# Head rotations on VectorE instead of GpSimd, and another order within the units of two attentions

## The chip, the cores and the metric

The kernel runs on one core of a Trainium2 chip. The time is the device time of one execution in microseconds, as a median of three runs. A core has five instruction queues that run beside each other and wait for each other only by semaphores: TensorE (PE; its weight loads are shown apart as PEld), VectorE (DVE), ScalarE (ACT), GpSimd (POOL) and SyncE (SP, which issues the loads from memory). Each queue runs in its own written order: an instruction that waits holds up all behind it.

## What is computed

Two transformer blocks on a sequence of 512 tokens of width 1024. The first is an RWKV layer and a differential attention layer with their MLPs; the second mixes a state space layer (SSD) with a latent attention (MLA), then attends to a memory of 256 rows, then a convolutional feed-forward. The change concerns two of these parts:

```python
# latent attention, 16 heads, 512 queries in blocks of 128
q = (rmsnorm_2(q_lat, q_norm_w) @ w_q_up).reshape(b, s, 16, 64 + 32)
q_nope, q_rope = jnp.split(q, [64], axis=-1)
q_rope = apply_rope_2(q_rope, cos, sin)       # t1*cos - t2*sin, t1*sin + t2*cos
sc = (einsum(qn, k_nope) + einsum(qr, k_rope)) * scale, masked
p = softmax(sc);  out = p @ v

# memory attention, 4 heads of width 256, 256 keys
p = softmax((q @ k.T) * 256 ** -0.5);  out = p @ v
```

## The kernel before

All activations lie with the feature on the partition and the token along the row. Weights come in slabs of 128 x 4096 float32, in halves of 2048 columns, and each is split into two float16 parts: ACT makes the high part (L419, helper `split_hi_part`), then DVE the low part (L439, `split_lo_part`). A projection with such weights is three float16 matmuls for each 128 rows of depth (L397 to L402).

**Latent attention.** Work is cut in 64 units n = 4 hd + i, one for each head hd (0 to 15) and block i of 128 queries (i = 0 to 3). Unit n has (i + 1) x 128 keys. PE, ACT and DVE each run a loop over n, written out by hand, and one unit passes through them so:

- PE `mla_scores` (L1194, L1196): scores and mask in a PSUM bank. For i = 0 it first waits for the semaphore `qrope`: the head's query must be rotated.
- DVE `unit_max` (L2326, L2327): row maximum and its negative scaled (`mx2`).
- ACT `unit_exp` (L1780): exponential and row sum (`ex2`), reading the sum back with a second operation.
- PE `turn_pe` (L1287): transposes the probabilities, one for each 128 keys. ACT `unit_turn` (L1786) copies them out (`turned`). DVE `unit_sum` (L2331) takes the reciprocal of the sum (`rsum`).
- PE `values_pe` (L1299): probabilities by values. It waits for `turned` and for `out_read` of the unit before. ACT `mla_out` (L1794) scales and copies the result (`out_read`).

Iteration n of the loops handles several units at a time: scores, maximum and exponential of unit n+3, turn of n+1, values and output of n. Between these stand pieces for heads to come: the query projection of head hd+2 (`query_up`, nine matmuls L402; ACT's `query_act`, L452, copies it and tells `qh`), the key projection of two heads (`key_up`, six matmuls), the turning of a finished pair of heads (`pair_out` L1204, `pair_act` L1774, `pair_dve` L2342), and in seven iterations, listed in `SPLITS`, half a weight slab. The rotation of a head's query is three operations of 32 x 512 float32: on POOL, L2752 to L2754, which waits for `qh` and tells `qrope`. POOL has nothing else to do by then. The query buffer `qh` has two places, for even and odd heads.

**Memory attention.** Units 64 to 79, each with 256 keys, run in the same manner (L1257 scores, L1287 turns, L1304 values on PE; L1780, L1786, L1801 on ACT). Here DVE divides before the turn: `unit_norm` (L2335 reciprocal, L2336 multiplication, which tells `prob`), and PE's turn waits for `prob`.

In the lists below `dve_step` and `act_step` are an engine's waits for its own last instruction, and `acc_full` and `acc_free` say that PE has filled a PSUM bank and that its reader is done.

## Time and profile before

| | |
|---|---|
| median of three runs | 3076.91 us (3075.47 to 3079.32) |
| the profiled execution | 3076.91 us, span 3075.1 us |
| PE busy | 2684.3 us, 87% |
| DVE busy | 1487.9 us, 48% |
| ACT busy | 1088.8 us, 35% |
| POOL busy | 374.0 us, 12% |
| mean granted clock of PE | 0.893 of full |

The span is the time from the first to the last instruction of the core in that execution. Busy time says how long an engine had something in work, not that this work set the end. In a list by time, each row is start, duration, engine, line, operation and operands, and in brackets how long the engine stood idle before it and who released it. The granted clock of PE is 1.00 at 2.4 GHz and 0.50 at 1.2 GHz; a value between them is the mean over a stretch that has both. The latent attention runs from 2210 to 2397 us, the memory attention from 2612 to 2651.

### The profile page before, as it was taken

The page shows a single profiled execution, that of the slowest core. Times are in us where ns is not written, and L with a number is a line of the kernel's source. Part 1 is how long each engine was busy: PE and PEld are TensorE (multiplying, and loading weights), DVE is VectorE, ACT ScalarE, POOL GpSimd, SP SyncE. Part 2 cuts the span into 40 slices and gives each one's busy share as a digit, 9 for nine tenths or more (in the row PEclk, how much of TensorE's full clock was granted, in tenths as well). Part 3 has the DMA queues.
Part 4 walks back from the last instruction along what each step waited for, and adds up shares of the span by engine and source line. Part 5 has one row for each costly group of instructions (what it writes and reads, how often), then busy time and mean ns, then how long its engine had stood idle before and what let it go on. Part 6 is the DMA issues. An engine that isn't in the chain of part 4 may idle for free. (4 is left out here: it accounts for less than half of the span.)

```text
span 3075.1 us, 45047 instructions
## 1 busy us (share of the span) xinstructions
PE 2684.3 (87%) x17880; PEld 1933.1 (63%) x17888; DVE 1487.9 (48%) x2441; ACT 1088.8 (35%) x2032; POOL 374.0 (12%) x576
## 2 busy tenths in 40 slices
PE   6849998689999799876999999777888789989998
PEld 5727887478888666645644475355655477764445
DVE  4464333566433634445654256334434153568853
ACT  3323333243232433433322334311366244443322
POOL 0032221230022400004101230000133000000000
PEclk9959998789999899968999999855688799999999
DMA  4200000013222201100232222200011024023222
GB/s 153 103 1 1 1 2 1 1 56 121 99 98 77 76 21 42 55 28 11 102 110 96 96 83 110 76 1 1 14 35 42 14 110 161 5 83 110 101 77 83
DMA packets 29393, 189.02 MB, mean 61 GB/s; under 512 B 3136, under 2 KB 5440, under 8 KB 8192
## 3 DMA queue, kind: packets, MB, share of 16 engines
q1 hardware_dynamic: 28672, 184.29, 16.5%
q8 instruction: 142, 2.33, 0.3%
q10 hardware_dynamic: 512, 1.85, 0.2%
q14 instruction: 67, 0.55, 0.1%
HBM read 184.03 MB, written 2.10 MB: 61 GB/s over the span
## 5 line engine op out<-in xcount | busy, mean ns | idle before, releaser
L439 DVE SCALAR_TENSOR_TENSOR wsp<-raw_w,wsp 128x2048 f16<-128x2048 f32 (+2 forms) x180 | 399.6, 2220 | 261.8 <-ACT wsp L419 254.2
L402 PE MATMUL ps<-hn,wsp 128*128 128x512 f16 x1968 | 428.1, 381 | 4.4 <-DVEq L239 4.4
L397 PE MATMUL ps<-hn,wsp 128*128 128x256 f16 (+1 forms) x2976 | 358.6, 284 | 45.4 <-DVEq L239 15.2
L419 ACT ACTIVATE wsp<-raw_w 128x2048 f16<-128x2048 f32 (+2 forms) x180 | 327.0, 1816 | 118.2 <-PE ps L400 48.2
L397 PEld LDWEIGHTS ps<-hn,wsp 128*128 128x128 f16 x2976 | 299.9, 102 | 101.4 <-POOL hn L862 16.6
L402 PE MATMUL ps<-big,wsp 128*128 128x512 f16 (+1 forms) x1740 | 345.6, 360 | 5.8 <-DVE big L390 4.2
L400 PE MATMUL ps<-hn,wsp 128*128 128x264 f16 x2880 | 340.9, 283 | 7.3 <-DVE hn L688 7.3
L402 PEld LDWEIGHTS ps<-hn,wsp 128*128 128x128 f16 x1968 | 193.1, 98 | 238.5 <-DVEq L239 4.7
L400 PEld LDWEIGHTS ps<-hn,wsp 128*128 128x128 f16 x2880 | 288.3, 100 | 56.3 <-issue 7.5
L402 PEld LDWEIGHTS ps<-big,wsp 128*128 128x128 f16 x1740 | 172.3, 100 | 170.2 <-issue 10.7
L397 PE MATMUL ps<-big,wsp 128*128 128x256 f16 (+1 forms) x1800 | 210.5, 280 | 21.0 <-DVEq L239 15.1
L397 PEld LDWEIGHTS ps<-big,wsp 128*128 128x128 f16 x1800 | 179.0, 100 | 50.7 <-ACT wk L452 15.2
L452 ACT ACTIVATE big<-ps 128x256 f32<-128x256 f32 (+3 forms) x142 | 69.3, 488 | 325.8 <-PE ps L400 158.3
L452 ACT ACTIVATE wk<-ps 128x512 f32<-128x512 f32 (+2 forms) x122 | 63.5, 520 | 286.3 <-PE ps L402 209.1
L761 POOL TENSOR_TENSOR wk<-wk 128x264 f32<-128x264 f32 (+3 forms) x138 | 138.3, 1002 | 205.6 <-ACT wk L741 196.8
L400 PE MATMUL ps<-big,wsp 128*128 128x264 f16 x1152 | 129.8, 276 | 0.0
L400 PEld LDWEIGHTS ps<-big,wsp 128*128 128x128 f16 x1152 | 112.7, 98 | 16.9
L759 POOL COPY wk<-wk 128x264 f32<-128x264 f32 (+3 forms) x18 | 8.6, 476 | 805.0 <-ACT wk L741 803.7
L462 PE MATMUL ps<-wk,cst 128*128 128x264 f32 x48 | 25.4, 684 | 79.6 <-DVE wk L2501 30.6
L1651 ACT ACTIVATE wk<-ps 128x528 f32<-128x528 f32 (+1 forms) x48 | 29.0, 604 | 172.5 <-PE ps L400 89.4
L2606 DVE TENSOR_REDUCE wk<-ps 128x1 f32<-128x144 f32 (+3 forms) x64 | 32.5, 508 | 115.3 <-PE ps L1499 113.3
L2326 DVE TENSOR_REDUCE wk<-ps 128x1 f32<-128x128 f32 (+2 forms) x80 | 38.2, 478 | 88.2 <-PE ps L1196 71.0
(366 smaller groups left out, 3627.6 us busy)
## 6 DMA issues: line engine op xcount, KB each, us to landing
raw_w<-slabs SPq DMA_DIRECT2D x162, 1024.0 KB, 4.9
raw_w<-slabs SPq DMA_DIRECT2D x10, 512.0 KB, 5.4
raw_w<-slabs SPq DMA_DIRECT2D x8, 384.0 KB, 4.8
h<-xin SPq DMA_DIRECT2D x1, 2112.0 KB, 7.8
out<-hn SPq DMA_DIRECT2D x8, 256.0 KB, 2.4
big<-memx ACTq DMA_DIRECT2D x1, 1024.0 KB, 4.7
sml<-small SPq DMA_DIRECT2D x1, 768.0 KB, 10.7
cst<-consts SPq DMA_DIRECT2D x1, 738.0 KB, 9.0
```

Source lines behind the costliest of these rows:

```text
L397: mm = L.eng.matmul(ps[:rows, b, 0:T // 2], lhsT, rhs[:, z, :], start=first, stop=last)
L400: mm = L.eng.matmul(ps[:rows, b + i, 0:T // 2], lhsT, rhs[:, i, :], start=first, stop=last)
L402: mm = L.eng.matmul(two(ps[:rows, b, 0:T]), lhsT, rhs, start=first, stop=last)
L419: L.fin(L.eng.activation(wsp[:, n % NW, 0, lo:hi], raw_w[:, q % 2, 0:hi - lo], ACT.Copy, scale=WSCALE), "hi")
L439: L.fin(L.eng.scalar_tensor_tensor(wsp[:, n % NW, 1, lo:hi], raw_w[:, q % 2, 0:hi - lo], WSCALE, wsp[:, n % NW, 0, lo:hi], ALU.mult, ALU.s ...
L452: return L.eng.activation(dst, src, ACT.Copy, scale=1.0 / WSCALE)
L462: m = L.eng.matmul(ps[:rows, b + z, 0:T0 // 2], lhsT, rhs[:, z * (T0 // 2):(z + 1) * (T0 // 2)], start=start, stop=stop)
L759: L.fin(L.eng.tensor_copy(acc[:, cols], src), name)
L761: L.fin(L.eng.tensor_tensor(acc[:, cols], acc[:, cols], src, ALU.add), name)
L1651: L.fin(act.activation(halves(sq[:, m % 2, 0:T], T), bank(b, T), ACT.Relu, scale=1.0 / WSCALE), "acc_free")
L2326: L.step(dve.tensor_reduce(stm[:, n % 4, 2:3], ps[:, b, 0:keys], AX, ALU.max))
L2606: L.step(dve.tensor_reduce(stt[:, n % 2, 4 + c:5 + c], flat[:, lo:hi], AX, ALU.max))
```

## The change

The rotation moves from POOL to DVE (`head_dve`), at i = 3 of every head. The query projection moves from i = 1 to i = 3 on PE and ACT, and the pair's turning from i = 3 to i = 1. In both attentions, ACT does the exponential of n+3 ahead of the turn's copy and of the output, and DVE the maximum of n+3 ahead of the reciprocal (or norm) of n+1. The seven places of weight splits and of `slabs_up`, which takes two new slabs into use, follow the query projections.

```diff
--- before.py
+++ after.py
@@ -325,7 +325,7 @@
         freed = {}
         sub_full = []
         pair_full = []
-        SPLITS = (20, 22, 23, 52, 53, 55, 57)
+        SPLITS = (20, 24, 25, 51, 52, 56, 57)
         units_at = []
 
         four = []
@@ -1224,14 +1224,14 @@
                     turn_pe(L, n + 1, (n + 1) % 4 + 1)
                 pe.wait_ge(sem("vm"), (0 if hd < 8 else 4) + i + 1)
                 values_pe(L, n, i + 1, None)
-                if n == 25:
+                if n == 26:
                     slabs_up()
-                if i == 3 and hd % 2 == 0 and hd:
+                if i == 1 and hd % 2 == 0 and hd:
                     pair_out(hd // 2 - 1)
-                if i == 1 and hd + 2 < 16:
-                    query_up(hd + 2)
                 if i == 2 and hd % 2 == 0 and hd + 2 < 16:
                     key_up(hd + 2)
+                if i == 3 and hd + 2 < 16:
+                    query_up(hd + 2)
                 if 28 <= n < 32:
                     values_up(n - 28)
             pair_out(7)
@@ -1811,17 +1811,17 @@
             unit_turn(0, 1)
             for n in range(64):
                 hd, i = n // 4, n % 4
+                if n + 3 < 64:
+                    unit_exp(n + 3, ((n + 3) % 4 + 1) * P, MLA_QK ** -0.5)
                 if n + 1 < 64:
                     unit_turn(n + 1, (n + 1) % 4 + 1)
                 mla_out(n)
-                if n + 3 < 64:
-                    unit_exp(n + 3, ((n + 3) % 4 + 1) * P, MLA_QK ** -0.5)
-                if i == 3 and hd % 2 == 0 and hd:
+                if i == 1 and hd % 2 == 0 and hd:
                     pair_act(hd // 2 - 1)
-                if i == 1 and hd + 2 < 16:
-                    query_act(hd + 2)
                 if i == 2 and hd % 2 == 0 and hd + 2 < 16:
                     key_act(hd + 2)
+                if i == 3 and hd + 2 < 16:
+                    query_act(hd + 2)
                 if 28 <= n < 32:
                     values_act(1, n - 28)
                 if n in SPLITS:
@@ -1883,11 +1883,11 @@
             unit_turn(64, 2)
             for n in range(64, 80):
                 hd, i = (n - 64) // 4, n % 4
+                if n + 3 < 80:
+                    unit_exp(n + 3, MEM, 1.0 / 16.0)
                 if n + 1 < 80:
                     unit_turn(n + 1, 2)
                 unit_out(n, [(hn[:, 2 * hd + x, i * P:(i + 1) * P], x) for x in range(2)])
-                if n + 3 < 80:
-                    unit_exp(n + 3, MEM, 1.0 / 16.0)
             for m in range(8):
                 late_unit_act(L, cnt, m, 0)
             for m in range(8):
@@ -2322,6 +2322,13 @@
             norm_few(24, 3, lambda j: V("mla_q_norm_w_2", j), "lat")
             norm_few(27, 2, lambda j: V("mla_kv_norm_w_2", j), "lat")
 
+            def head_dve(hd):
+                L.take("qh")
+                q = qh[R, hd % 2, :]
+                L.step(tt(t, qh[96:P, hd % 2, :], trig[96:P, :], ALU.mult))
+                L.step(tt(q, q, trig[R, :], ALU.mult))
+                L.fin(tt(q, q, t, ALU.add), "qrope")
+
             def unit_max(n, keys, scale, b):
                 L.step(dve.tensor_reduce(stm[:, n % 4, 2:3], ps[:, b, 0:keys], AX, ALU.max))
                 L.fin(ts(stm[:, n % 4, 0:1], stm[:, n % 4, 2:3], -scale, None, ALU.mult), "mx2")
@@ -2343,17 +2350,21 @@
                 L.tell("mix2")
 
             sq_ = MLA_QK ** -0.5
+            head_dve(0)
+            head_dve(1)
             for n in range(3):
                 unit_max(n, (n + 1) * P, sq_, acc_next())
             unit_sum(0)
             for n in range(64):
                 hd, i = n // 4, n % 4
+                if n + 3 < 64:
+                    unit_max(n + 3, ((n + 3) % 4 + 1) * P, sq_, acc_next())
                 if n + 1 < 64:
                     unit_sum(n + 1)
-                if n + 3 < 64:
-                    unit_max(n + 3, ((n + 3) % 4 + 1) * P, sq_, acc_next())
-                if i == 3 and hd % 2 == 0 and hd:
+                if i == 1 and hd % 2 == 0 and hd:
                     pair_dve(hd // 2 - 1)
+                if i == 3 and hd + 2 < 16:
+                    head_dve(hd + 2)
                 if n in SPLITS:
                     split_lo_part(L, dcnt)
             pair_dve(7)
@@ -2389,10 +2400,10 @@
                 unit_max(n, MEM, 1.0 / 16, acc_next())
             unit_norm(64, MEM)
             for n in range(64, 80):
+                if n + 3 < 80:
+                    unit_max(n + 3, MEM, 1.0 / 16, acc_next())
                 if n + 1 < 80:
                     unit_norm(n + 1, MEM)
-                if n + 3 < 80:
-                    unit_max(n + 3, MEM, 1.0 / 16, acc_next())
             dve.wait_ge(sem("out_read"), 80)
             for j in range(8):
                 L.step(dve.tensor_copy(sc[:, j % 2, 0:SEQ], n2(j)))
@@ -2743,16 +2754,6 @@
             post_adds(L, pcnt, SEQ, [(7, 1)])
             halves_pool(SEQ, 1, n2, n2, 56)
 
-            R = slice(64, 96)
-            t = sc[R, 0, 0:SEQ]
-            L.take("krope")
-            for hd in range(16):
-                q = qh[R, hd % 2, :]
-                L.take("qh")
-                L.step(pool.tensor_tensor(t, qh[96:P, hd % 2, :], trig[96:P, :], ALU.mult))
-                L.step(pool.tensor_tensor(q, q, trig[R, :], ALU.mult))
-                L.fin(pool.tensor_tensor(q, q, t, ALU.add), "qrope")
-
 
 def kernel(**inputs):
     import concourse.bacc as bacc
```

DVE in latent attention, where L2326 and L2327 are the maximum, L2331 the reciprocal and L2342 the pair. Before, i = 3 with a finished pair, and the next i = 0:

```order
L2331 RECIPROCAL wk<-wk 128x1 [waits ex2,mx2]
L2326 TENSOR_REDUCE wk<-ps 128x1 [waits acc_full,rsum]
L2327 TENSOR_SCALAR wk<-wk 128x1 [waits dve_step]
L2342 TENSOR_TENSOR big<-ps,big 128x2x256 [waits st_full,pair_hi,mx2]
L2331 RECIPROCAL wk<-wk 128x1 [waits st_free,ex2]
L2326 TENSOR_REDUCE wk<-ps 128x1 [waits acc_full,rsum]
L2327 TENSOR_SCALAR wk<-wk 128x1 [waits dve_step]
L2331 RECIPROCAL wk<-wk 128x1 [waits ex2,mx2]
```

After, from the last two instructions of one head's i = 3 (with `head_dve`, L2328 to L2330; the maximum is L2333 and L2334 here, the reciprocal L2338, the pair L2349) over i = 0 and 1 of the next, and the finished pair:

```order
L2334 TENSOR_SCALAR wk<-wk 128x1 [waits dve_step]
L2338 RECIPROCAL wk<-wk 128x1 [waits ex2,mx2]
L2328 TENSOR_TENSOR wk<-wk 32x512 [waits qh,rsum]
L2329 TENSOR_TENSOR wk<-wk 32x512 [waits dve_step]
L2330 TENSOR_TENSOR wk<-wk 32x512 [waits dve_step]
L2333 TENSOR_REDUCE wk<-ps 128x1 [waits acc_full,qrope]
L2334 TENSOR_SCALAR wk<-wk 128x1 [waits dve_step]
L2338 RECIPROCAL wk<-wk 128x1 [waits ex2,mx2]
L2333 TENSOR_REDUCE wk<-ps 128x1 [waits acc_full,rsum]
L2334 TENSOR_SCALAR wk<-wk 128x1 [waits dve_step]
L2338 RECIPROCAL wk<-wk 128x1 [waits ex2,mx2]
L2349 TENSOR_TENSOR big<-ps,big 128x2x256 [waits st_full,pair_hi,rsum]
```

The rotation, which waits for `qh`, now stands between the reciprocal of one iteration and the maximum of the next.

ACT in latent attention, where L1780 is the exponential, L1786 the turn's copy, L1794 the output and L452 with 128x512 the query's copy. Before, iterations i = 0, 1 (with the query) and 2:

```order
L1780 ACTIVATE wk<-ps,wk 128x512 [waits mx2,out_read]
L1786 COPY wk<-ps 128x384 [waits acc_free,pT]
L1794 ACTIVATE wk<-ps,wk 128x64 [waits rsum,pv2,turned]
L1780 ACTIVATE wk<-ps,wk 128x128 [waits mx2,out_read]
L452 ACTIVATE wk<-ps 128x512 [waits acc_free,acc_full]
L1786 COPY wk<-ps 128x512 [waits acc_free,pT]
L1794 ACTIVATE wk<-ps,wk 128x64 [waits rsum,pv2,turned]
L1780 ACTIVATE wk<-ps,wk 128x256 [waits mx2,out_read]
```

After, iterations i = 3 (with the query), 0 and 1:

```order
L1780 ACTIVATE wk<-ps,wk 128x384 [waits acc_free,mx2]
L1786 COPY wk<-ps 128x128 [waits acc_free,pT]
L1794 ACTIVATE wk<-ps,wk 128x64 [waits rsum,pv2,turned]
L452 ACTIVATE wk<-ps 128x512 [waits acc_full,out_read]
L1780 ACTIVATE wk<-ps,wk 128x512 [waits acc_free,mx2]
L1786 COPY wk<-ps 128x256 [waits acc_free,pT]
L1794 ACTIVATE wk<-ps,wk 128x64 [waits rsum,pv2,turned]
L1780 ACTIVATE wk<-ps,wk 128x128 [waits mx2,out_read]
L1786 COPY wk<-ps 128x384 [waits acc_free,pT]
```

The exponential came last in an iteration and comes first; the query's copy has moved from i = 1 to the end of i = 3.

PE in latent attention, where L402 x8 is the query projection and L1194 128x128, which waits for `qrope`, the first scores of the next head but one. After, from the projection to these scores, with only i = 0 between:

```order
L402 MATMUL ps<-big,wsp 128x512 [waits acc_free]
L402 MATMUL ps<-big,wsp 128x512 x8
L1194 MATMUL ps<-wk 128x512 [waits acc_free]
L1196 MATMUL ps<-cst 128x128
L1287 MATMUL ps<-cst,wk 128x128 [waits turned,ex2]
L1287 MATMUL ps<-cst,wk 128x128
L1299 MATMUL ps<-big,wk 128x64 [waits out_read,turned,vm]
L1194 MATMUL ps<-wk 128x128 [waits acc_free,kh,qrope]
```

Before, the same projection stood behind the values of i = 1, ahead of i = 2, 3 and 0:

```order
L1299 MATMUL ps<-big,wk 128x64 [waits out_read,turned,vm]
L1299 MATMUL ps<-big,wk 128x64
L402 MATMUL ps<-big,wsp 128x512 [waits acc_free]
L402 MATMUL ps<-big,wsp 128x512 x8
L1194 MATMUL ps<-wk 128x256 [waits acc_free]
L1196 MATMUL ps<-cst 128x128
L1287 MATMUL ps<-cst,wk 128x128 [waits turned,ex2]
L1287 MATMUL ps<-cst,wk 128x128 x3
L1299 MATMUL ps<-big,wk 128x64 [waits out_read,turned,vm]
L1299 MATMUL ps<-big,wk 128x64 x2
```

DVE in memory attention, L2326 and L2327 being the maximum, L2335 and L2336 the norm (its second operation tells `prob`). Before, from the norm of the first unit:

```order
L2335 RECIPROCAL wk<-wk 128x1 [waits ex2,mx2]
L2336 TENSOR_SCALAR wk<-wk 128x256 [waits dve_step]
L2335 RECIPROCAL wk<-wk 128x1 [waits ex2,prob]
L2336 TENSOR_SCALAR wk<-wk 128x256 [waits dve_step]
L2326 TENSOR_REDUCE wk<-ps 128x1 [waits acc_full,prob]
L2327 TENSOR_SCALAR wk<-wk 128x1 [waits dve_step]
L2335 RECIPROCAL wk<-wk 128x1 [waits ex2,mx2]
L2336 TENSOR_SCALAR wk<-wk 128x256 [waits dve_step]
```

After, L2333 and L2334 being the maximum, L2342 and L2343 the norm:

```order
L2342 RECIPROCAL wk<-wk 128x1 [waits ex2,mx2]
L2343 TENSOR_SCALAR wk<-wk 128x256 [waits dve_step]
L2333 TENSOR_REDUCE wk<-ps 128x1 [waits acc_full,prob]
L2334 TENSOR_SCALAR wk<-wk 128x1 [waits dve_step]
L2342 RECIPROCAL wk<-wk 128x1 [waits ex2,mx2]
L2343 TENSOR_SCALAR wk<-wk 128x256 [waits dve_step]
L2333 TENSOR_REDUCE wk<-ps 128x1 [waits acc_full,prob]
L2334 TENSOR_SCALAR wk<-wk 128x1 [waits dve_step]
```

The norm of the second unit stood ahead of the fourth maximum, and stands behind it.

## Rows read from the trace of the kernel before

**Rows 1.** The page, first part: busy time of each engine, share, instructions.
```profile
PE 2684.3 (87%) x17880; PEld 1933.1 (63%) x17888; DVE 1487.9 (48%) x2441; ACT 1088.8 (35%) x2032; POOL 374.0 (12%) x576
```
**Rows 2.** Busy time by stretch: PE, PEld, DVE, ACT, POOL, then clock, DMA.
```profile
2205.00:2390.00 185.00, 160.44 (x903) 108.19 (x901) 72.27 (x206) 125.41 (x304) 60.49 (x47) 0.88 0.11 38
```
**Rows 3.** Timeline of PE in latent attention, heads 2 and 3: start, duration.
```profile
2238.55 1.46 PE L402 MATMUL ps<-big,wsp 128*128 128x512 f16 x6
2239.84 0.81 PE L1194 MATMUL ps<-wk 96*128 96x384 f32 x2
...
2241.95 1.02 PE L1194 MATMUL ps<-wk 96*128 96x512 f32 x2
...
2243.26 0.44 PE L1194 MATMUL ps<-wk 96*128 96x128 f32 x2
...
2244.66 0.63 PE L1299 MATMUL ps<-big,wk 128*128 128x64 f32 x4 [0.57 <-ACT wk L1794]
2245.13 2.11 PE L402 MATMUL ps<-big,wsp 128*128 128x512 f16 x9
2247.07 0.60 PE L1194 MATMUL ps<-wk 96*128 96x256 f32 x2
...
2248.62 0.54 PE L1194 MATMUL ps<-wk 96*128 96x384 f32 x1
```
**Rows 4.** Timeline of POOL: first operation of three rotations, two heads apart.
```profile
2237.98 1.27 POOL L2752 TENSOR_TENSOR wk<-wk 32x512 f32<-32x512 f32 x1 [4.09 <-ACTq L239]
...
2257.01 1.26 POOL L2752 TENSOR_TENSOR wk<-wk 32x512 f32<-32x512 f32 x1 [4.09 <-ACTq L239]
...
2288.00 1.26 POOL L2752 TENSOR_TENSOR wk<-wk 32x512 f32<-32x512 f32 x1 [11.56 <-ACTq L239]
```
**Rows 5.** View of line 2305, a DVE operation of the rotation's shape: durations min/median/max.
```profile
L2305 DVE TENSOR_TENSOR wk<-big,wk x1: 684/684/684, 2151.0 to 2151.0; 32x512 f32<-32x512 f32 x1
```
**Rows 6.** Groups by line and shape, 2205 to 2390: busy us, mean ns, idle before.
```profile
L1794 ACT ACTIVATE wk<-ps,wk 128x64 f32<-128x64 f32 x61 | 19.2, 314 | 5.3 <-PE ps L1299 1.5 <-DVE wk L2331 1.0
...
L439 DVE SCALAR_TENSOR_TENSOR wsp<-raw_w,wsp 128x2048 f16<-128x2048 f32 x6 | 14.4, 2405 | 20.8 <-ACT wsp L419 20.8
...
L419 ACT ACTIVATE wsp<-raw_w 128x2048 f16<-128x2048 f32 x6 | 11.5, 1910 | 0.9 <-ACT wk L1780 0.7
...
L2326 DVE TENSOR_REDUCE wk<-ps 128x1 f32<-128x512 f32 x16 | 11.1, 692 | 9.1 <-PE ps L1196 8.8
L1780 ACT ACTIVATE wk<-ps,wk 128x512 f32<-128x512 f32 x16 | 11.0, 687 | 14.8 <-DVE wk L2327 14.2
...
L452 ACT ACTIVATE wk<-ps 128x512 f32<-128x512 f32 x15 | 9.0, 597 | 8.3 <-PE ps L402 7.6
```
**Rows 7.** Timeline of all engines in memory attention, PE and DVE shown.
```profile
2624.89 1.03 PE L1257 MATMUL ps<-big 128*128 128x256 f32 x4
...
2625.75 0.38 PE L1287 MATMUL ps<-cst,wk 128*128 128x128 f32 x2
...
2626.02 0.42 DVE L2326 TENSOR_REDUCE wk<-ps 128x1 f32<-128x256 f32 x1 [0.78 <-PE ps L1257]
...
2626.86 1.03 PE L1257 MATMUL ps<-big 128*128 128x256 f32 x4
2626.86 0.35 DVE L2336 TENSOR_SCALAR wk<-wk 128x256 f32<-128x256 f32 x1
```
**Rows 8.** Busy time by stretch of 2 and 5 us, for PE's clock.
```profile
2266.00:2268.00 2.00, 0.92 (x7) 0.53 (x6) 0.42 (x1) 1.95 (x2) 0.00 (x0) 1.00 0.00 0
...
2270.00:2272.00 2.00, 0.50 (x3) 0.18 (x1) 1.35 (x6) 0.75 (x3) 0.00 (x0) 0.50 0.47 96
...
2400.00:2405.00 5.00, 5.00 (x17) 1.91 (x16) 0.00 (x0) 0.00 (x0) 0.00 (x0) 0.71 0.00 0
...
2714.00:2716.00 2.00, 0.85 (x7) 0.82 (x8) 1.04 (x2) 0.83 (x3) 0.00 (x0) 1.00 0.00 0
```
**Rows 9.** Timeline of PE: the projection that follows latent attention.
```profile
2397.68 14.62 PE L402 MATMUL ps<-big,wsp 128*128 128x512 f16 x55 [1.62 <-issue]
```

## The prediction, made before the changed kernel ran

> **What bounds the kernel now.** I read the page first: PE is busy 2684.3 us of 3075.1 (87%), every other engine under half, so a change counts only where it makes PE wait or lowers PE's clock [rows 1]. The chain that ended last is no help, since it covers only the end of the program. The diff touches two stretches, so I went to those. In the first (latent attention, 2205 to 2390 us, 64 units of 128 queries) PE is busy 160.4 of 185.0 us at a mean granted clock of 0.88 [rows 2]; in the second (memory attention, 16 units) its matmuls follow each other without a gap [rows 7]. ACT needs 125.4 us and DVE 72.3 us of the 185: neither is the bound, but PE takes its next step only after theirs, so their order in the queue is what matters.
>
> **PE's work in the first stretch.** Successive starts give the work of one unit [rows 3], with i the unit's place in its head of four. i=0 (scores of 512 keys, 2 turns, values): 2241.95 to 2243.26, 1.31 us. i=1: 2243.26 to 2245.13 less 0.8 of standing still ahead of the values of 2244.66, 1.06. i=2: 2247.07 to 2248.62, 1.55. i=3: 2239.84 to 2241.95, 2.11, of which the turning of a finished pair in every second head is 0.45 (4 transposes of 0.11), so 1.66. The query projection takes 1.94 (2245.13 to 2247.07), the key projection, every second head, 1.29 (2238.55 to 2239.84). Two heads are 2 x (5.58 + 1.94) + 1.29 + 0.45 = 16.8 us. What they really take is the distance of every second rotation on POOL: 2257.01 - 2237.98 = 19.0 [rows 4]. So 2.2 us per pair is waiting today, and removing every wait in seven pairs could give back 15 us at most.
>
> **Part 1: rotation from POOL to DVE, query projection from i=1 to i=3.** POOL needs 3 x 1.26 us for a head, 3.8 us [rows 4]; a DVE operation of the same shape takes 0.684 [rows 5], with about 0.04 between two that is 3 x 0.72 = 2.16. The rotation gets 1.6 us shorter. But the room for it shrinks more. Today, between the end of the query projection (i=1) and the matmul that needs it (the 128-key scores issued in the next head's i=1), PE has i=2, i=3 and i=0 to do: 4.5 us, 5.8 with the key. After, only i=0 lies between: 1.31 us. ACT reads the projection 0.2 us after PE ends it and takes 0.60 [rows 6], and then come the rotation's 2.16: 3.1 us with the hand-overs. PE waits 1.8 us per head.
>
> The second cost is what stands behind. DVE waits for "qh" at the head of its queue, so the next maximum (512 keys) comes after the rotation, and since ACT now does the exponential ahead of the turn's copy and the output, these wait too (order listing of DVE and of ACT). Stepped with time 0 at PE's start of i=3 in a head without a key projection: PE ends scores, turn and values at 1.66 and the query projection at 3.60. ACT copies it 3.80 to 4.40; DVE rotates 4.50 to 6.66. PE does i=0 until 4.91, then waits until 6.68. DVE: maximum 6.66 to 7.39 and its scaling to 7.58 (0.692 [rows 6], and the small operation with its hand-over). ACT: exponential 7.60 to 8.49 (0.687 [rows 6], and 0.2 for reading the sum), copy of two turns to 8.89, output (0.314 [rows 6]) to 9.23. PE: scores and turns 6.68 to 7.34, then values only at 9.33: 2.0 us more. i=2 starts at 9.73, and ACT, now full, holds its values by 0.1 us and the following i=3's by 0.7. The next i=3 starts at 11.37, and its query projection ends at 15.67: one head takes 15.67 - 3.60 = 12.1 us, of which 7.5 are work. The same stepping with pair and key gives 13.7 us of which 9.3 are work. A pair of heads then takes 25.7 instead of 19.0: 6.7 us more at full clock. Heads 0 to 13 have such a projection, seven pairs: **+47 us**.
>
> **Part 2: maximum ahead of norm, exponential ahead of turn, in memory attention.** Today PE's round is 1.97 us (scores 2624.89 to scores 2626.86) [rows 7]. DVE's maximum starts 1.13 us after PE's scores start (2626.02), and the norm of the unit that PE turns at 2625.75 has run before the maximum, while the scores were still being made. After, DVE's norm(n+1) stands behind maximum(n+3), which needs the scores just issued, and PE's turn(n+1) stands right behind these scores. The round becomes: 1.13, then maximum, scaling, reciprocal and norm in DVE's own step (2626.02 to 2626.86 + 0.35, 1.19), 0.06 to hand over (an estimate, as small as other hand-overs), and turn and values, 1.11 (2625.75 to 2626.86): 3.49 us. In the 13 rounds that issue scores that is 13 x 1.52 = **+20 us** at full clock. ACT's new order is hidden: its exponential starts 1.8 us after the scores and its copy ends 3.2 us after them, before PE's next values, a round later.
>
> **Part 3: the weight splits.** Today a 2048-column split blocks ACT 1.910 and DVE 2.405, one after the other [rows 6], and three of them make a pair of heads 2288.00 - 2257.01 = 31.0 us long, 12.0 over the quiet 19.0 [rows 4]. After, a full split is serial for the exponential behind it: ACT 1.9, DVE 2.4, maximum, scaling and hand-over 0.5, 4.8 in all, a short one (half the columns) 2.7: 4.8 + 4.8 + 2.7 = 12.3. The four later ones cost 4 x 4.8 = 19 so reckoned, and four times today's mean of 4.0, 16, at least. Their places (24, 25, 51, 56 for 22, 23, 53, 55) only follow the projections that free the weights. I take the difference as 0, with 10 us either way. Loads from memory do not come in: they are issued when a half is used up, several units ahead in both.
>
> **Part 4: the clock.** The new waits are short, but PE's granted clock is seen to fall from 1.00 to 0.50 (2.4 to 1.2 GHz) behind such waits: it stood at 1.00 in 2266 to 2268, where PE was busy 0.92 of 2 us, and at 0.50 in 2270 to 2272 [rows 8]. Where it came back: PE works without a gap from 2397.68 on, and the mean of 2400 to 2405 is 0.71, so half clock ended near 2402.9 [rows 8, 9]. In the stepped head PE works 0.7 us of the 4.4 between 4.91 and 9.33, less than in 2266 to 2272, so I expect a fall in every head, and, as an estimate from those 5.2 us and from a head's period of 12, 5 to 8 us of work at half clock behind it; that work would have taken half of it, 2.5 to 4 us less, of which the later 0.8 of waiting hides a part. I take 2.4 us per head, 14 heads: **+34 us**. Bounds: 0 (never falls), and half clock throughout, where the same stepping with doubled PE times gives 37.2 us per pair, 80 us over part 1's seven times 25.7. For memory attention, the round at half clock is 2.0 (the 1.13 with the scores' 0.86 (2624.89 to 2625.75) doubled), DVE's 1.25, and 2.2 behind: 5.5 us, 2.0 more, 26 us for 13 rounds. Rows speak both ways: 0.92 of 2 us was soon followed by half clock, but a stretch with 0.85 of 2 us, 2714 to 2716, kept 1.00 [rows 8]. I take half: **+13 us**.
>
> The Trainium skill (TensorE: Matmul & The Clock Gate, section "A second HAM failure mode: psum-queue depth-cycling") tells that frequent small idle times between groups of matmuls make the clock go up and down between its two levels and that the re-warming is paid between bursts. By that rule the memory rounds would alternate, which is the 13 us; by the row of 2714 to 2716 alone they would cost 0, and by those of 2266 to 2272 they would cost 26.
>
> **Sum.** 47 + 20 + 0 + 34 + 13 = 114 us on the profiled execution's own 3076.91 us (span 3075.1), which is also the median: 3191 us.
>
> **Rivals.** (a) The clock holds: 2714 to 2716 speaks for it, 2266 to 2272 against [rows 8]. 47 + 20: 3144 us. (b) The clock stays at half in both stretches: for it, each head brings a new fall before steady work; against, at half clock PE would be busy 33.6 of 37.2 us, and from 2397.68 on, at work throughout, it was back by 2402.9 [rows 8, 9]. (37.2 - 19.0) x 7 = 127, and 20 + 26: 3250 us. (c) DVE has slack enough and PE's queue runs far enough ahead that the rotation's wait is absorbed, and only memory attention pays: for it, DVE is busy 39% of the stretch; against, PE's scores wait for "qrope" in order. 3077 + 20 + 13: 3110 us. (d) The other side, faster: the rotation is 1.6 us shorter than POOL's, and the exponential ahead of the copy feeds PE's turns sooner, so that PE's present waits (15 us) go: 3062 us. It decides if ACT has the new query out while PE still has over 2.5 us of work before the scores that need it; the rows leave 1.31. (e) The orders do not matter: 3077.
>
> **Chances.** Forecast 0.57; (a) 0.15; (b) 0.10; (c) 0.08; (d) 0.06; (e) 0.04. A measurement tells 0.2%, 6 us, from no change: faster 0.06, same 0.04, slower 0.90. The range runs from (a) less 10 us for the splits to just under (b), which leaves out (c), (d), (e) and most of (b): 3134 to 3245.
>
> **What would show it.** In latent attention: PE's 128-key scores waiting about 1.8 us for DVE's last rotation once per head, and PE's first values behind them 2 us for ACT's output; rotations of every second head 26 us apart at full clock, more with the clock below 1.00 each head; 33 us more busy time on DVE there (48 x 0.684). In memory attention: PE's turns waiting 1.3 to 1.5 us for DVE's norm in 13 rounds, rounds of 3.5 us, or 5.5 where the clock is half. I am wrong if rotations stay under 20 us apart, or if memory rounds stay near 2 us.

## The result, and where the time went

The changed kernel takes 3182.4 us (median of 4 runs, 3179.8 to 3187.1) against 3076.2 us for the kernel before on the same chip: a ratio of 1.0346, with a 95% interval of 1.0328 to 1.0364. It is 3.5% slower, and the forecast was 3191 us with a range of 3134 to 3245. The profiled execution of the changed kernel took 3180.9 us with a span of 3179.1, so 104.0 us more span than the 3075.1 of before.

The page of the changed kernel, first part, answers to [rows 1]: busy us, share, instructions.

```profile
PE 2731.7 (86%) x17888; PEld 1962.7 (62%) x17888; DVE 1518.9 (48%) x2489; ACT 1088.4 (34%) x2032; POOL 311.4 (10%) x528
```

PE is busy 47.4 us longer in the whole program with the same matmuls, and the other 56.6 of the 104 us are idle time of PE. That split says little of the change itself: of the 47.4 us, 32.8 lie in latent attention and 12.7 ahead of it, where PE's instructions are the same and the time is only 5.2 us longer. So the stretches are read one by one. DVE has 31 us more and POOL 63 us less: that is the rotation, moved.

The span divides by PE's own lines. Latent attention runs from the first to the last start of line 1196 (the mask's matmul, one per unit), memory attention from the first start of line 1257 (scores) to the last of line 1304 (values). The kernel before, then the changed one; durations are min/median/max in ns:

```profile
L1196 PE MATMUL ps<-cst x64: 219/221/314, 2210.5 to 2385.8; 128*128 128x128 bf16 x64
L1257 PE MATMUL ps<-big x64: 379/379/792, 2611.8 to 2643.3; 128*128 128x256 f32 x64
L1304 PE MATMUL ps<-wk,big x128: 275/275/348, 2620.0 to 2650.3; 128*128 128x128 f32 x128
```
```profile
L1196 PE MATMUL ps<-cst x64: 219/221/314, 2215.7 to 2470.8; 128*128 128x128 bf16 x64
L1257 PE MATMUL ps<-big x64: 379/379/793, 2694.9 to 2745.5; 128*128 128x256 f32 x64
L1304 PE MATMUL ps<-wk,big x128: 275/275/348, 2704.4 to 2754.0; 128*128 128x128 f32 x128
```

| stretch | before | after | difference | the sum had |
|---|---|---|---|---|
| up to the first latent scores | 2210.5 | 2215.7 | +5.2 | 0 |
| latent attention | 175.3 | 255.1 | +79.8 | 47 + 34 |
| between the two (projections) | 226.0 | 224.1 | -1.9 | 0 |
| memory attention | 38.5 | 59.1 | +20.6 | 20 + 13 |
| after it | 424.8 | 425.1 | +0.3 | 0 |

**Latent attention: waits and clock.** The windows of just that stretch, before and after (length, then busy PE, PEld, DVE, ACT, POOL, then clock):

```profile
2210.50:2386.10 175.60, 153.12 (x865) 104.03 (x863) 70.24 (x200) 120.57 (x295) 55.30 (x43) 0.87 0.12 38
```
```profile
2215.70:2471.10 255.40, 185.91 (x864) 126.77 (x863) 98.96 (x243) 121.07 (x295) 0.00 (x0) 0.77 0.08 27
```

PE's idle time is the length less its busy time: 22.5 us before, 69.5 after, so +47.0. Its busy time for the same matmuls is +32.8, and the granted clock fell from 0.87 to 0.77. The prediction had 47 of waits and 34 of clock. The waits view of PE in the changed kernel, for the same stretch (who waited for whom, us in total, times, longest), shows the two that it named:

```profile
PE ps L1299 <- ACT wk L1794: 45.0, 20, 4.9
PE ps L1194 <- DVE wk L2330: 21.6, 14, 2.0
```

Line 1299 is PE's values, 1794 ACT's output, 1194 the scores, 2330 the last operation of the rotation. In the same stretch of the kernel before, the first of these pairs stood at 13.3 us in 15 times, and instead of the second PE waited 1.8 us in 4 times for POOL's rotation. Up to the end of the last unit the first pair is 14.5 us in 17 times before and 47.0 in 22 after; the figures for other kernels below are counted that way. One quiet head of the changed kernel, from the timeline of all engines (start, duration, and in brackets the idle time before it and its releaser):

```profile
2259.19 2.11 PE L402 MATMUL ps<-big,wsp 128*128 128x512 f16 x9
...
2262.42 0.69 DVE L2328 TENSOR_TENSOR wk<-wk 32x512 f32<-32x512 f32 x1 [2.98 <-ACTq L239]
...
2264.57 0.69 DVE L2333 TENSOR_REDUCE wk<-ps 128x1 f32<-128x512 f32 x1
...
2264.60 0.49 PE L1194 MATMUL ps<-wk 96*128 96x128 f32 x2 [1.99 <-DVE wk L2330]
...
2265.49 0.69 ACT L1780 ACTIVATE wk<-ps,wk 128x512 f32<-128x512 f32 x1 [3.22 <-DVE wk L2334]
...
2266.79 0.31 ACT L1794 ACTIVATE wk<-ps,wk 128x64 f32<-128x64 f32 x1
...
2267.24 1.09 PE L1299 MATMUL ps<-big,wk 128*128 128x64 f32 x4 [1.77 <-ACT wk L1794]
```

Read it downwards: query projection, rotation on DVE, PE's scores 1.99 us late for it (the longest of the 14; eleven heads have 1.70 or 1.71, and two 0.41); the 512-key maximum stands right behind the rotation, the exponential behind the maximum, the turn's copy and then the output behind the exponential, and PE's values 1.77 us late for these. Then the clock, in windows of 4 us around the same place (length, PE busy and so on, clock the third number from the right):

```profile
2260.00:2264.00 4.00, 2.61 (x14) 1.34 (x11) 1.51 (x3) 1.18 (x3) 0.00 (x0) 1.00 0.01 2
2264.00:2268.00 4.00, 1.64 (x10) 1.42 (x10) 2.16 (x7) 2.22 (x7) 0.00 (x0) 0.78 0.00 0
2268.00:2272.00 4.00, 4.00 (x17) 3.33 (x17) 0.74 (x3) 1.96 (x6) 0.00 (x0) 0.50 0.00 0
2272.00:2276.00 4.00, 4.00 (x16) 2.64 (x15) 0.87 (x3) 1.25 (x4) 0.00 (x0) 0.50 0.00 0
```

It was 1.00 before the two waits, and for the 8 us of gapless work behind them it stood at 0.50 (1.2 GHz). It came back before the next pair of waits, mostly to 1.00, and fell again in nearly every head. It did not in the head at 2337.06, where the first wait was 0.41 us (six matmuls of the value projection, lines 1181 to 1183, stand ahead of the scores there) and the second 1.77: it stayed at 1.00 from 2332 to 2352.

**Memory attention.** A round of the changed kernel, from the timeline, answers to [rows 7]:

```profile
2719.91 1.03 PE L1257 MATMUL ps<-big 128*128 128x256 f32 x4
...
2721.05 0.42 DVE L2333 TENSOR_REDUCE wk<-ps 128x1 f32<-128x256 f32 x1 [2.36 <-PE ps L1257]
...
2721.89 0.35 DVE L2343 TENSOR_SCALAR wk<-wk 128x256 f32<-128x256 f32 x1
...
2722.30 0.44 PE L1287 MATMUL ps<-cst,wk 128*128 128x128 f32 x2 [1.36 <-DVE wk L2343]
...
2723.47 0.81 PE L1257 MATMUL ps<-big 128*128 128x256 f32 x3
```

The round is 2723.47 - 2719.91 = 3.56 us against 1.97 in [rows 7]; 13 x 1.59 = 20.7 us. The clock stayed full: every 4 us window from 2704 to 2756 has 1.00, and the median of line 1304 is 275 ns in both kernels.

**What the unchanged stretches do.** Of the 5.2 us ahead of latent attention, 3.9 arise in a stretch that the change does not touch (2010 to 2205 us, where PE works in short groups with the clock at 0.50 to 0.57). Among the kernels below, those with the same instructions up to there start their first latent scores anywhere from 2209.7 (e9) to 2220.3 us (e2; about 5 us of that difference is there by 2010 already), and the unchanged stretch between the two attentions takes 217.5 (f4) to 226.0 us (before). So a difference of a few us between two profiled executions says little of an edit here; the length of the touched stretch says more.

### The profile page after: what moved, and what is told of

The parts are those of the page before. It is cut to its first block and busy times, and to the rows that moved or that the text cites. A ratio compares the mean times of both kernels' runs of the same rounds, so it can differ in the third digit from the quotient of the medians.

```text
span 3179.1 us, 45052 instructions
## 1 busy us (share of the span) xinstructions
PE 2731.7 (86%) x17888; PEld 1962.7 (62%) x17888; DVE 1518.9 (48%) x2489; ACT 1088.4 (34%) x2032; POOL 311.4 (10%) x528
## 5 line engine op out<-in xcount | busy, mean ns | idle before, releaser
L402 PE MATMUL ps<-hn,wsp 128*128 128x512 f16 x1968 | 426.6, 380 | 4.4 <-DVEq L239 4.4
L402 PE MATMUL ps<-big,wsp 128*128 128x512 f16 (+1 forms) x1740 | 353.7, 366 | 7.3 <-DVE big L390 4.2
L402 PEld LDWEIGHTS ps<-hn,wsp 128*128 128x128 f16 x1968 | 192.8, 98 | 237.3 <-DVEq L239 4.7
L402 PEld LDWEIGHTS ps<-big,wsp 128*128 128x128 f16 x1740 | 174.8, 101 | 177.4 <-issue 20.4
L397 PEld LDWEIGHTS ps<-big,wsp 128*128 128x128 f16 x1800 | 178.9, 100 | 50.5 <-ACT wk L452 15.2
L452 ACT ACTIVATE big<-ps 128x256 f32<-128x256 f32 (+3 forms) x142 | 69.3, 488 | 325.0 <-PE ps L400 157.4
L452 ACT ACTIVATE wk<-ps 128x512 f32<-128x512 f32 (+2 forms) x122 | 63.4, 520 | 298.0 <-PE ps L402 218.9
L1299 PE MATMUL ps<-big,wk 128*128 128x64 f32 x320 | 62.4, 345 | 47.4 <-ACT wk L1794 47.0
L1299 PEld LDWEIGHTS ps<-big,wk 128*128 128x128 f32 x320 | 58.9, 266 | 53.3 <-issue 53.2
## 6 DMA issues: line engine op xcount, KB each, us to landing
sml<-small SPq DMA_DIRECT2D x1, 768.0 KB, 10.6
```

Source lines behind the costliest of these rows:

```text
L397: mm = L.eng.matmul(ps[:rows, b, 0:T // 2], lhsT, rhs[:, z, :], start=first, stop=last)
L402: mm = L.eng.matmul(two(ps[:rows, b, 0:T]), lhsT, rhs, start=first, stop=last)
L452: return L.eng.activation(dst, src, ACT.Copy, scale=1.0 / WSCALE)
L1299: mm = pe.matmul(ps[:, 7, 0:64], pT[:, n % 2, b, :], Vt[hd // 8][:, b, (hd % 8) * 64:(hd % 8 + 1) * 64], start=b == 0, stop=b == nb - 1)
```

## The experiments

The latent column runs from the first to the last start of line 1196, idle and busy are PE's in it; the ratio is to the kernel before, timed beside it.

| kernel | us | ratio [95%] | latent | idle | busy | memory |
|---|---|---|---|---|---|---|
| before | 3076.2 | 1 | 175.3 | 22.5 | 153.1 | 38.5 |
| after | 3182.4 | 1.0346 [1.0328, 1.0364] | 255.1 | 69.5 | 185.9 | 59.1 |
| e1_mem_both | 3096.1 | 1.0064 [1.0047, 1.0081] | 175.2 | 22.2 | 153.3 | 58.4 |
| e2_mem_act | 3080.9 | 1.0014 [1.0005, 1.0023] | 173.5 | 21.9 | 151.9 | 42.6 |
| e3_mem_gap | 3139.2 | 1.0208 [1.0190, 1.0226] | 175.3 | 22.3 | 153.3 | 105.3 |
| e4_lat_order | 3124.2 | 1.0153 [1.0137, 1.0169] | 220.2 | 54.2 | 166.4 | 38.0 |
| f1_lat_act | 3122.8 | 1.0151 [1.0136, 1.0166] | 223.6 | 56.4 | 167.5 | 37.4 |
| f2_query_late | 3114.7 | 1.0120 [1.0100, 1.0139] | 211.3 | 44.7 | 166.9 | 38.0 |
| e5_rope_dve | 3100.8 | 1.0078 [1.0062, 1.0095] | 193.5 | 32.6 | 161.2 | 37.4 |
| e6_order_rope | 3156.5 | 1.0256 [1.0237, 1.0276] | 258.0 | 65.7 | 192.6 | 37.3 |
| e7_after_pool | 3169.5 | 1.0305 [1.0289, 1.0320] | 245.0 | 66.5 | 178.9 | 62.7 |
| f3_query_early | 3076.2 | 0.9998 [0.9986, 1.0010] | 173.7 | 23.0 | 151.0 | 37.9 |
| e9_late_lo | 3061.8 | 0.9956 [0.9941, 0.9971] | 165.7 | 13.6 | 152.4 | 37.4 |
| f4_early_lo | 3062.5 | 0.9954 [0.9938, 0.9970] | 162.6 | 14.8 | 148.1 | 38.3 |

### Memory attention

**e1_mem_both**: the kernel before with the new order of memory attention alone.

```diff
                 # DVE
-                if n + 1 < 80: unit_norm(n + 1, MEM)
                 if n + 3 < 80: unit_max(n + 3, MEM, 1.0 / 16, acc_next())
+                if n + 1 < 80: unit_norm(n + 1, MEM)
                 # ACT
+                if n + 3 < 80: unit_exp(n + 3, MEM, 1.0 / 16.0)
                 if n + 1 < 80: unit_turn(n + 1, 2)
                 unit_out(...)
-                if n + 3 < 80: unit_exp(n + 3, MEM, 1.0 / 16.0)
```

> The kernel before, with only the memory attention in the new order: DVE's maximum ahead of the norm, ACT's exponential ahead of copy and output. Theory: PE's turns wait for the norm in 13 rounds, rounds of 3.5 us for 2.0, and PE's clock stays at 2.4 GHz as in the changed kernel's trace: +20 us, 3097 us, the whole of what the changed kernel lost there. Rival: the memory rounds kept full clock only by what went before them, and alone they fall to half clock: +33 to +46 us, 3110 to 3123 us.

Measured: 3096.1 us, and memory attention went from 38.5 to 58.4 us, +19.9. The stretch costs the same alone as within the whole change, and the clock in it was 1.00 from 2616 on.

**e2_mem_act**: only the lower, ACT half of that diff.

> The kernel before, with only ACT's order in the memory attention changed (exponential ahead of turn's copy and output), DVE's left as it was. Theory: all of the cost is DVE's order, ACT's is hidden within PE's round: within 2 us of the kernel before. Rival: ACT's order carries part of it, since the copy and the output now wait for a maximum: +5 us or more.

Measured: 3080.9 us, +4.6, between what the theory and the rival had, and the stretch itself +4.1. Its timeline has a wait that e1 hides, since there PE is late anyway:

```profile
2638.58 1.13 PE L1304 MATMUL ps<-wk,big 128*128 128x128 f32 x8 [0.41 <-ACT hn L1803]
```

Line 1803 of ACT copies the values of the unit before out of PSUM, and behind the exponential it comes 0.4 us too late: 4.6 us in 9 such waits, against 1.1 in 2 before. So ACT's half is not free; it is hidden only by DVE's half, which carries the 20 us.

**e3_mem_gap**: e1 with the row maximum of memory attention taken four times, to widen PE's gap by 3 x 0.46 us without touching PE.

```diff
             def unit_max(n, keys, scale, b):
+                for _ in range(3 if n >= 64 else 0):
+                    L.step(dve.tensor_reduce(stm[:, n % 4, 2:3], ps[:, b, 0:keys], AX, ALU.max))
```

> The memory attention in the new order, with each of its row maxima taken four times instead of once (the same value; 3 x 0.46 us more between PE's scores and its turn). This asks what PE's clock does with a longer gap. If it stays at full clock: rounds of 4.9 us, 13 x 1.4 = 18 us over the kernel with the new order alone, about 3116 us. If it falls to half clock: rounds of 6.8 us, 13 x 3.3 = 43 us over that kernel, about 3140 us.

Measured: 3139.2 us, 43 us over e1, of which 13 x 3 x 0.46 = 18 is the added work of DVE. The round's rows and the windows of PE alone, first of e3, then of e1:

```profile
2661.15 1.91 PE L1257 MATMUL ps<-big 128*128 128x256 f32 x4
...
2665.80 0.69 PE L1287 MATMUL ps<-cst,wk 128*128 128x128 f32 x2 [2.74 <-DVE wk L2338]
...
2667.99 1.91 PE L1257 MATMUL ps<-big 128*128 128x256 f32 x4
...
2672.00:2676.00 4.00, 3.28 (x13) 0.50 0.01 2
```
```profile
2632.00:2636.00 4.00, 2.20 (x14) 1.00 0.00 0
```

With gaps of 1.36 us in a round of 3.56 the clock stayed at 1.00; with gaps of 2.74 it stood at 0.50, but for a short return (0.85 from 2652 to 2656), and the round was 6.84.

The gap alone does not settle it. e7_after_pool (below) has the same order in memory attention and the same gaps of 1.36 us, and its first rounds ran at half clock, from 2687 to 2697:

```profile
2690.08 1.91 PE L1257 MATMUL ps<-big 128*128 128x256 f32 x4
2693.36 0.69 PE L1287 MATMUL ps<-cst,wk 128*128 128x128 f32 x2 [1.36 <-DVE wk L2336]
...
2695.54 1.87 PE L1257 MATMUL ps<-big 128*128 128x256 f32 x4
...
2692.00:2696.00 4.00, 2.64 (x12) 0.50 0.00 0
```

That round is 5.46 us, the 5.5 of the prediction's half clock; the ones beside it, partly at 1.00, are 4.57 and 4.41. From 2698 on the clock was 1.00 to the end. e7's memory attention is 62.7 us long, 3.6 more than in the changed kernel, of the 26 that half clock throughout would cost. The fall that the prediction gave half a chance exists with this kernel's own gaps, then, and in the profiled executions of the changed kernel and of e1 it did not happen. What decides it no run here shows.

### Latent attention: what the unit order costs

**e4_lat_order**: the kernel before with the new order of the units in latent attention alone, on both engines; rotation on POOL, query projection at i=1.

```diff
                 # DVE
+                if n + 3 < 64: unit_max(n + 3, ((n + 3) % 4 + 1) * P, sq_, acc_next())
                 if n + 1 < 64: unit_sum(n + 1)
-                if n + 3 < 64: unit_max(n + 3, ((n + 3) % 4 + 1) * P, sq_, acc_next())
                 # ACT
+                if n + 3 < 64: unit_exp(n + 3, ((n + 3) % 4 + 1) * P, MLA_QK ** -0.5)
                 if n + 1 < 64: unit_turn(n + 1, (n + 1) % 4 + 1)
                 mla_out(n)
-                if n + 3 < 64: unit_exp(n + 3, ((n + 3) % 4 + 1) * P, MLA_QK ** -0.5)
```

> The kernel before, with only the order within a unit of latent attention changed (maximum ahead of reciprocal, exponential ahead of turn's copy and output); rotation on POOL, query projection at i = 1. Theory: in this place the order costs little, because a unit's maximum is ready well before PE needs the copy, and only behind weight splits the copy waits for DVE's low half: +5 to +10 us, about 3084 us. Rival: the order alone is a main cause: +30 us or more.

Measured: 3124.2 us, +48, and my expectation of it was far off. The stretch is 44.9 us longer: 31.7 of idle PE and 13.2 of clock. One place of its timeline:

```profile
2265.63 1.08 PE L1194 MATMUL ps<-wk 96*128 96x512 f32 x2
...
2266.88 0.69 DVE L2326 TENSOR_REDUCE wk<-ps 128x1 f32<-128x512 f32 x1 [1.49 <-PE ps L1196]
...
2267.85 0.69 ACT L1780 ACTIVATE wk<-ps,wk 128x512 f32<-128x512 f32 x1 [1.17 <-DVE wk L2327]
...
2269.14 0.31 ACT L1794 ACTIVATE wk<-ps,wk 128x64 f32<-128x64 f32 x1
...
2269.60 1.09 PE L1299 MATMUL ps<-big,wk 128*128 128x64 f32 x4 [1.70 <-ACT wk L1794]
```

No rotation stands on DVE here, and PE's values still wait 1.70 us. From PE's start of the scores to the start of ACT's output it is 3.5 us in series, maximum, exponential and copy, and PE has too little to do meanwhile (two turns, one value, the next 128-key scores, three turns). In the old order the copy and the output run while DVE takes the maximum, and the exponential comes last.

In the seven heads with a finished pair e4 has a longer wait, 3.05 us and more:

```profile
2252.77 0.69 DVE L2342 TENSOR_TENSOR big<-ps,big 128x512 f16<-128x512 f32 x1 [1.95 <-ACT big L1774]
...
2256.33 1.09 PE L1299 MATMUL ps<-big,wk 128*128 128x64 f32 x4 [3.06 <-ACT wk L1794]
```

The pair, still at i=3, stands on DVE ahead of the 512-key maximum and waits for ACT. The changed kernel has the pair at i=1 and waits 1.77 us in both kinds of heads. So e4 holds some 1.3 us in each of seven heads, 9 us in all, that the changed kernel does not have, and its 44.9 us are not simply the order's share of the 79.8. The move of the pair had no run of its own.

**f1_lat_act**: only ACT's half of that diff.

> The kernel before, with ACT's half of the new unit order in latent attention alone: the exponential of unit n+3 ahead of the turn's copy and the output; DVE keeps its old order, and rotation and projections stay where they were. Both halves together made the stretch 45 us longer, and their trace shows PE's values of i=1 standing 1.7 to 3.1 us for ACT's output, which stands behind the 512-key exponential, which waits for DVE's maximum of scores just issued. Theory (ACT's queue alone is the cause): the same stretch, 3120 to 3127 us, PE's wait for ACT's output about 55 us. Rival (DVE's half holds it up, since the reciprocal that scales the output now stands behind the maximum): at most 5 us over the kernel before, 3077 to 3082 us.

Measured: 3122.8 us and a stretch of 223.6, against 220.2 with both halves; PE waits 57.0 us for ACT's output, the theory's 55. ACT's queue makes the whole cost, and DVE's new order adds nothing to it. DVE's new order without ACT's was not run.

### Latent attention: rotation and query projection

**f2_query_late**: the kernel before with the query projection at i=3, the rotation on DVE behind it and the new places of the splits, but the old unit order.

```diff
-        SPLITS = (20, 22, 23, 52, 53, 55, 57)
+        SPLITS = (20, 24, 25, 51, 52, 56, 57)
...
-                if i == 1 and hd + 2 < 16: query_up(hd + 2)
+                if i == 3 and hd + 2 < 16: query_up(hd + 2)
...
-                if i == 1 and hd + 2 < 16: query_act(hd + 2)
+                if i == 3 and hd + 2 < 16: query_act(hd + 2)
...
+                if i == 3 and hd + 2 < 16: head_dve(hd + 2)
```

> The kernel before, with the query projection at i=3, its rotation on DVE and the splits' new places, but with the old unit order on ACT and DVE (and the pair at i=3). Theory (the two waits of the changed kernel add): what is left is the rotation's wait, 1.7 us per head for 14 heads = 24 us, and a clock that falls behind it for 0 to 2 us per head: 3100 to 3130 us, the middle 3115. Rival (they overlap, either of the two alone gives nearly the whole loss, as the POOL rotation's 3.6 us did in the variant of the changed kernel): 3135 us or more. Rival (the query's place costs nothing, all of it is the unit order and DVE's rotation as placed at i=1): 3100 us, with no PE scores waiting for the rotation.

Measured: 3114.7 us against the 3115 of the first theory. The waits of PE in its stretch:

```profile
PE ps L1194 <- DVE wk L2330: 20.6, 14, 1.9
PE ps L1299 <- ACT wk L1794: 14.2, 17, 2.6
```

The rotation's wait is that of the changed kernel (21.6 in 14), the output's wait that of the kernel before (14.5 in 17). The stretch is 36.0 us longer, the order alone made it 44.9 longer, and 36.0 + 44.9 = 80.9 stands against 79.8 for both. That close agreement is partly chance. By the table, PE's idle time grows by 22.2 in f2 and 31.7 in e4, 53.9 together, but by 47.0 in the changed kernel, and its busy time by 13.8 and 13.2, 27.0 together, but by 32.8. The 9 us of e4's pairs are enough for the 6.9 us less of waiting, and the clock took 5.8 us more. Both waits are there side by side in the changed kernel, neither covered by the other; that much of the stepping f2 shows.

**e5_rope_dve**: the kernel before with the rotation on DVE, right behind the query projection at i=1, and nothing else. **e6_order_rope**: the same with e4's new unit order.

```diff
+                if i == 1 and hd + 2 < 16:
+                    head_dve(hd + 2)
                 if n in SPLITS:
                     split_lo_part(L, dcnt)
...
-            for hd in range(16):   # POOL: the rotation
```

> The kernel before, with only the rotation moved from POOL to DVE, right behind the query projection at i = 1. Theory: the rotation ends 1.6 us earlier than on POOL, and the maximum that stands behind it is late by 2 us, but the exponential comes last in ACT's iteration and is not needed for two iterations: between -2 and +5 us, about 3078 us. Rival: DVE's blocked queue is by itself the main cost of the change: +30 us or more.

> Both edits together, query projection still at i = 1: rotation on DVE, and the new order within a unit. Theory: the late maximum now holds up the exponential that stands ahead of the copy and output that PE's next values need: about 2.7 us in heads without a key projection and 1.4 in those with, 29 us over seven pairs, and some clock: 3105 to 3125 us. If the two edits only add up, it is the sum of the two kernels with one edit each, about 3085 us.

Measured: e5 3100.8 us, e6 3156.5, both above what I had expected, e5 just under its rival (26.1 us over the kernel before timed beside it, against 30). e5's stretch is 18.2 us longer, 10.1 of it idle. No scores wait for the rotation, but the 2.1 us of rotation stand on DVE ahead of the next maxima, so that exponential and output come late: PE waits for the output 24.5 us in 32 times instead of 14.5 in 17. The other 7 us of its time are the 10.0 by which its first scores start later, most of it in the varying stretch ahead, less 2.7 behind latent attention. With the new order (e6) the stretch is 82.7 us longer, more than 44.9 + 18.2. PE's idle time rises by 43.2 us, close to the 31.7 + 10.1 of the two kernels with one edit each, and its busy time by 39.5 against 13.2 + 8.1. So the waits add here, and the excess of 18 us is clock; why the clock fell so much more is open.

**e7_after_pool**: the changed kernel with the rotation back on POOL.

```diff
-                if i == 3 and hd + 2 < 16:
-                    head_dve(hd + 2)
...
+            for hd in range(16):   # POOL: the rotation, as before
```

> The changed kernel with the rotation back on POOL, all else changed, query projection at i = 3. Theory: PE waits for the rotation 3.7 us per head (3.8 us of POOL for 2.2 of DVE) where it waited 1.8, but the maximum is not blocked and the 2 us wait for ACT's output goes: 0 to 12 us less than the changed kernel, about 3175 us. Rival: DVE's blocked queue is most of the cost: 3130 us or less. Rival: POOL's longer rotation outweighs it: over 3190 us.

Measured: 3169.5 us, 13 less than the changed kernel, and a stretch 10.1 us shorter, of which 3.0 are idle time and 7.1 the clock. POOL takes 3.8 us for what DVE does in 2.1, and still it is the better place:

```profile
PE ps L1194 <- POOL wk L2754: 49.4, 14, 5.5
PE ps L1299 <- ACT wk L1794: 15.4, 10, 5.6
```

The scores wait 3.5 us per head in the mean instead of 1.5, but meanwhile DVE is free for the maximum and ACT for exponential and output, and the second wait is down to what the kernel before has. On DVE the same two add up.

### Towards a faster kernel

**f3_query_early**: the kernel before with the query projection at i=0, the other direction.

```diff
-                if n == 25: slabs_up()
+                if n == 24: slabs_up()
-                if i == 1 and hd + 2 < 16: query_up(hd + 2)
+                if i == 0 and hd + 2 < 16: query_up(hd + 2)
...
-                if i == 1 and hd + 2 < 16: query_act(hd + 2)
+                if i == 0 and hd + 2 < 16: query_act(hd + 2)
```

> The kernel before, with the query projection one unit earlier, at i=0 (and the slabs opened one unit earlier, at n=24). The other direction of the change. Theory: PE's values of i=1 stand 14.5 us in 17 waits for ACT's output today; with 1.94 us of projection ahead of them, that wait is covered, and POOL's rotation has one unit more: 8 to 14 us less, 3063 to 3069 us. Rival (ACT's work per head is unchanged and the copy of the query now stands ahead of the turn's copy that i=1 needs, so the wait only moves to i=1's turn or to i=2): 3074 to 3082 us.

Measured: 3076.2 us, no change; the rival held. The wait for the output went from 14.5 us in 17 times to 13.9 in 11, and stands at i=2 now ("[1.04 <-ACT wk L1794]" ahead of a group of six values). Moving PE's work does not shorten ACT's queue.

**e9_late_lo**: the kernel before with DVE's half of a weight split one unit later, behind the next maximum.

```diff
-                if n in SPLITS:
+                if n - 1 in SPLITS:
                     split_lo_part(L, dcnt)
```

> The kernel before, with DVE's half of a weight split one unit later, behind the next maximum. Theory (a split delays PE because DVE's 2.4 us, which wait for ACT's 1.9 us, stand ahead of the next reciprocal and maximum): a part of the 4.0 us per split goes, 1.5 to 2 us each for 7 splits: 10 to 14 us less, 3063 to 3067 us, and less time at half clock. Rival (ACT's 1.9 us in front of the copy and the output are what PE waits for, DVE only follows): within 3 us of the kernel before, 3074 to 3080 us.

Measured: 3061.8 us, ratio 0.9956: faster than both kernels. The stretch is 9.6 us shorter, 8.9 of it idle time. The rest of the 14.7 us lies outside it, in stretches that vary by themselves, and is not shown to be the edit's. The timelines behind the first full split, of the kernel before and then of e9:

```profile
2267.57 2.29 DVE L439 SCALAR_TENSOR_TENSOR wsp<-raw_w,wsp 128x2048 f16<-128x2048 f32 x1 [3.06 <-ACT wsp L419]
...
2270.56 0.29 DVE L2326 TENSOR_REDUCE wk<-ps 128x1 f32<-128x128 f32 x1
...
2271.13 0.37 ACT L1780 ACTIVATE wk<-ps,wk 128x128 f32<-128x128 f32 x1 [2.81 <-DVE wk L2327]
...
2273.50 1.94 PE L1299 MATMUL ps<-big,wk 128*128 128x64 f32 x8 [1.33 <-ACT wk L1794]
```
```profile
2264.26 0.29 DVE L2326 TENSOR_REDUCE wk<-ps 128x1 f32<-128x128 f32 x1 [0.27 <-DVE wk L2331]
...
2266.86 2.29 DVE L439 SCALAR_TENSOR_TENSOR wsp<-raw_w,wsp 128x2048 f16<-128x2048 f32 x1 [2.12 <-ACT wsp L419]
...
2267.64 0.37 ACT L1780 ACTIVATE wk<-ps,wk 128x128 f32<-128x128 f32 x1
...
2270.00 1.94 PE L1299 MATMUL ps<-big,wk 128*128 128x64 f32 x8 [0.43 <-ACT wk L1794]
```

In the kernel before DVE's half waits 3.06 us for ACT's half and then takes 2.29, with the maximum of the next unit behind it, and ACT's exponential stands 2.81 us. In e9 that maximum is done before, and the exponential follows ACT's output at once.

**f4_early_lo**: both edits, f3's and e9's.

> The kernel before, with DVE's half of a split one unit later and the query projection one unit earlier, both together. Alone, the first made the latent stretch 9.6 us shorter and the second 1.6 us (PE's waits for POOL's rotation, 4.2 us in 8 rows, went to none, while those for ACT's output stayed at 14). Theory (the two gains are of different waits and add): 11 us off the stretch, 3060 us, 0 to 3 us below the kernel with the late half alone. Rival (the wait that the earlier query projection leaves is the late low half's own, since the slabs are now opened one unit earlier and wait for it): 3065 to 3072 us.

Measured: 3062.5 us. The stretch, 162.6 us, is 3.1 shorter than e9's and 12.7 shorter than that of before, as the first theory had it, but in the whole time it cannot be told from e9: here the first scores start at 2217.3, in e9 at 2209.7, with the same instructions ahead. e9 is the simpler, and the one to take.

## Why the prediction came out, step by step

**The rotation's wait, 1.8 us per head: right.** 21.6 us in 14 waits: 1.70 to 1.99 us in twelve heads and 0.41 in two. In these two, value projections stand between, PE's work that the sum had left out. f2 has the wait alone with 20.6. One reading under this step is not in its row: the 0.8 us of standing still ahead of 2244.66 is 0.57 there [rows 3], and a head whose values did not wait took 1.11 us for i=1 (2252.97 to 2254.08), against the 1.06 used.

**ACT's output behind the exponential, 2.0 us: right in size, and wider than its words.** 1.77 us in the head shown. The prediction told it as what stands behind the rotation; e4 and f1 show it just as large (1.70 us) with no rotation on DVE at all. The stepping counted it correctly, because the scores were issued late and everything followed from them. But I read its words and not its sum when I expected 5 to 10 us of e4 and got 48. It is the larger part of the latent loss (44.9 us in e4, of which about 9 are the pairs, out of 79.8), and ACT's half of the order makes it.

**Waits 47 us, clock 34: right in total, and in part by luck.** 47.0 and 32.8 by the windows. But the sum counted seven like pairs of heads, 6.7 us of waits and 4.8 of clock each. Cut at the masks (line 1196) of the same units in both kernels, the stretch shows where PE's waits (length less busy time) and its busy time grew, in us:

| units | waits | PE busy | clock before, after |
|---|---|---|---|
| 0 to 8 | +2.8 | -1.2 | 0.89, 1.00 |
| 8 to 24, two quiet pairs | +11.9 | +14.4 | 1.00, 0.76 |
| 24 to 32, behind the first splits | +5.7 | +3.6 | 0.74, 0.67 |
| 32 to 40, where the rotation waits 0.41 | +5.6 | +2.3 | 1.00, 0.94 |
| 40 to 48, one quiet pair | +5.8 | +6.8 | 1.00, 0.78 |
| 48 to the end | +15.2 | +6.7 | 0.77, 0.70 |

A quiet pair waits 5.8 to 5.9 us more, not 6.7, and loses 6.8 to 7.2 to the clock, not 4.8. Where splits stand, the kernel before was at half clock for long already, so there was less clock left to lose. And behind the last splits PE waits 4.15, 3.44, 2.96 and 4.94 us for ACT's output, longer than in any quiet head. These misses cancel.

The rotations tell the same of pairs of heads: the first operation of the rotation comes at 2363.77 and again at 2395.13 two heads later, 31.4 us; the sum had 25.7 at full clock and 2 x 2.4 for the fall, 30.5.

**The splits, 0 with 10 either way: right as far as it was read.** The two heads with the first three splits took 2334.89 - 2293.28 = 41.6 us between rotations (line 2328), 10.2 over a quiet pair of 31.4; before it was 12.0 over 19.0 [rows 4]. The four later splits were not set against a quiet pair; the units from 48 on, where they stand, lost 21.9 us, less than two quiet pairs. The rows read, from DVE's timeline of the changed kernel:

```profile
2293.28 0.69 DVE L2328 TENSOR_TENSOR wk<-wk 32x512 f32<-32x512 f32 x1 [2.69 <-ACTq L239]
...
2334.89 0.69 DVE L2328 TENSOR_TENSOR wk<-wk 32x512 f32<-32x512 f32 x1 [2.74 <-ACTq L239]
...
2363.77 0.69 DVE L2328 TENSOR_TENSOR wk<-wk 32x512 f32<-32x512 f32 x1 [2.69 <-ACTq L239]
...
2395.13 0.69 DVE L2328 TENSOR_TENSOR wk<-wk 32x512 f32<-32x512 f32 x1 [2.70 <-ACTq L239]
```

**Memory attention at full clock, 20 us: right.** Rounds of 3.56 us for 3.49, waits of 1.36 in all rounds but one, as said, 20.6 us. "ACT's new order is hidden" holds only beside DVE's: alone it costs 4.

**The clock in memory attention, 13 us: wrong.** This is the step that failed. It was half of 26, a compromise between two rows of [rows 8], and in the changed kernel the clock did not fall: 0. The row of 2714 to 2716 (0.85 busy of 2 us at 1.00) gave the right answer there and in e1. It is not a safe guide either: in e7 the same rounds ran at half clock for 10 us and lost 3.6. The rows of 2266 to 2272 stood among waits of 1.55 and 1.50 us, hardly longer than the 1.36 here, so the length of one wait does not tell the two apart, and what does stays open.

The Trainium skill (TensorE: Matmul & The Clock Gate, section "A second HAM failure mode: psum-queue depth-cycling"), cited for the alternation, tells of a clock that goes up and down with frequent small idle times. Latent attention of the changed kernel agrees (1.00, 0.78, 0.50 within the head shown). Its memory attention, with a gap of 1.36 us in every 3.56, does not: 1.00 throughout. e7's fell once, from 2687 to 2697, and did not fall again.

Without that term the sum is 101 us against 104.0 of span; the 3.0 left over are the unchanged stretches (5.2 - 1.9 + 0.3 = 3.6) less 0.6 of small errors. The forecast of 3191 was 8.6 us above the median of 3182.4 and 10 above the profiled execution: the 13 us, less those 3.0.

**The rivals.** (a) and (b), the clock held or stayed at half, are out: it fell and rose in nearly every head of latent attention. (c) is out by the 79.8 us, (d) by both waits; its own condition, over 2.5 us of PE's work before the scores, was not met. (e) is out by the 3.5% themselves. That POOL's longer rotation beats DVE's (e7) shows from the other side how little the 1.6 us were worth.

## What to carry to other kernels

In a software-pipelined loop over several engines, step the queues for one full period and ask of each instruction what is ahead of it in its own queue: work for a later unit that itself waits for another engine, placed ahead of what PE needs next, turns parallel legs into a series, even on an engine that is not the bound. Count a short operation at the place where it stands and not by its duration: the rotation was faster on DVE than on POOL and cost more there. And where a sum of waits and clock agrees with the whole, look whether it also agrees part by part: here the total of latent attention was met with both terms off in each quiet pair. With large side jobs that two engines do in turn (the splits), it paid in e9 to let DVE do the next unit's maximum before it waits for ACT's half.

## What the runs showed of the hardware

- Regular gaps need not cost the clock, and can: with 1.36 us idle in rounds of 3.56 us it stood at 1.00 through 13 rounds (e1, the changed kernel), but with the same gaps it stood at 0.50 from 2687 to 2697 in e7, with a round of 5.46 us, and then at 1.00 for the rest. With 2.74 us idle in rounds of 6.84 us it stood at 0.50 nearly throughout (e3). What lies between was not tried.
- Behind two waits of 1.99 and 1.77 us, 2.6 us apart, 8 us of gapless work ran at 0.50 (changed kernel, 2268 to 2276); behind waits of 0.41 and 1.77 us it stayed at 1.00 the first time (2337 to 2352) and was at 0.50 from 2355 the second. Clock made 32.8 of the 79.8 us lost in latent attention.
- In a stretch of short matmul groups (2010 to 2205 us) the clock hung between 0.50 and 0.57. Kernels with the same instructions up to there reached the next stage up to 10.6 us apart, about half of it from ahead of that stretch.
